# Proportional interleaving against list scheduling by a cost model, in the projection stage of a hybrid encoder block

**Trace summary.** How to read it: one execution, slowest core, us unless ns; L and a number is a source line. 1 busy time by engine, 2 the same in 40 slices (tenths; PEclk the granted TensorE clock), 3 DMA queues, 4 the chain that set the end, 5 groups by cost and what they waited for, 6 DMA issues and landing times. The chain is left out here.

```text
span 3855.1 us, 42353 instructions; the slowest of 8 cores (3828.6 to 3855.1 us)
## 1 busy us (share of the span) xinstructions
PE 3018.4 (78%) x14088; PEld 1301.2 (34%) x14088; DVE 1059.7 (27%) x1749; ACT 1419.1 (37%) x2598; POOL 70.7 (2%) x135
## 2 busy tenths in 40 slices
PE   4999999999445555554367788888749999999999
PEld 2444444444212222221122222222224444444444
DVE  1222222222134444446322111111112222222222
ACT  1111111111035555554256777887412221222221
POOL 3000000000000000000000000000030000000000
PEclk9999999999767777787599999999969999999999
DMA  9501111101341111112621110110194001110111
GB/s 168 111 33 34 66 66 66 50 25 53 106 107 39 57 48 48 48 48 57 117 67 56 45 56 34 34 45 25 52 180 104 33 33 66 66 43 24 66 61 44
DMA packets 95938, 239.00 MB, mean 62 GB/s; under 512 B 11840, under 2 KB 41792, under 8 KB 95040
## 3 DMA queue, kind: packets, MB, share of 16 engines
q1 hardware_dynamic: 76864, 196.20, 16.1%
q0 software_dynamic: 18864, 40.10, 6.7%
HBM read 206.36 MB, written 69.99 MB: 72 GB/s over the span
## 5 line engine op out<-in xcount | busy, mean ns | idle before, releaser
L142 ACT ACTIVATE B_PT<-B_pS 128x512 bf16<-128x512 f32 (+3 forms) x1152 | 558.8, 561 | 114.5 <-PE B_pS L167 107.6
L167 PE MATMUL B_pO<-B_PT,B_Vst 128*128 128x512 bf16 (+3 forms) x1152 | 423.7, 372 | 142.7 <-ACT B_PT L142 135.4
L167 PE MATMUL B_pS<-B_qc,B_Kst 128*128 128x512 bf16 (+3 forms) x1152 | 411.4, 375 | 83.2 <-DMA B_qc<-qTd 83.2
L142 ACT ACT_TABLE_LOAD x150 | 192.4, 1283 | 532.6 <-DMA B_xin<-x1s 107.6
L167 PE MATMUL C_pa<-C_hT,C_W 128*128 128x512 bf16 x1408 | 345.7, 390 | 26.9 <-DVE C_hT L145 24.5
L167 PE MATMUL A_pa<-A_hT,A_W 128*128 128x512 bf16 x1408 | 334.3, 380 | 28.2 <-DMA A_W<-f1w 15.2
L167 PE MATMUL C_pb<-C_hT,C_W 128*128 128x512 bf16 x1408 | 336.5, 382 | 0.0
L167 PE MATMUL A_pb<-A_hT,A_W 128*128 128x512 bf16 x1408 | 333.7, 380 | 0.0
L167 PE MATMUL A_py<-A_W,A_aT 128*128 128x512 bf16 x1408 | 308.6, 379 | 7.6 <-DVE A_aT L145 7.6
L167 PE MATMUL C_py<-C_W,C_aT 128*128 128x512 bf16 x1408 | 308.6, 379 | 7.6 <-DVE C_aT L145 7.6
L142 ACT ACTIVATE C_sil<-C_pa 128x512 f32<-128x512 f32 x176 | 105.2, 598 | 474.1 <-PE C_pa L167 474.0
(11 more groups left out here) (120 smaller groups left out, 2322.4 us busy)
## 6 DMA issues: line engine op xcount, KB each, us to landing
A_xin<-x SPq DMA_DIRECT2D x32, 512.0 KB, 4.7
A_xres<-x SPq DMA_DIRECT2D x32, 512.0 KB, 5.4
x1s<-A_xres SPq DMA_DIRECT2D x32, 512.0 KB, 3.0
B_xin<-x1s SPq DMA_DIRECT2D x32, 512.0 KB, 4.9
B_xres<-x1s SPq DMA_DIRECT2D x32, 512.0 KB, 4.0
x2s<-B_xres SPq DMA_DIRECT2D x32, 512.0 KB, 2.9
C_xin<-x2s SPq DMA_DIRECT2D x32, 512.0 KB, 4.8
C_xres<-x2s SPq DMA_DIRECT2D x32, 512.0 KB, 5.4
```

The lines of the kernel that those rows point to most:

```text
L142: return self.op("act", lambda e: e.activation(out=out, in_=in_, func=func, **kw), rd, wr, extra)
L167: fns.append((lambda o, l, r, st, sp: (lambda e: e.matmul(o, lhsT=l, rhs=r, start=st, stop=sp)))(o, l, r, st, sp))
```

**Old kernel.**

- time, median of 2 runs: 3852.2 us
- profiled execution, slowest core (cores 3828.6 to 3855.1): span 3855.1 us
- TensorE matmul busy: 3018.4 us (78%)
- ScalarE busy: 1419.1 us (37%)
- VectorE busy: 1059.7 us (27%)
- ScalarE table loads, whole kernel: 150, 192.4 us
- window 1150 to 1200 us, inside B1: TensorE, VectorE, ScalarE busy: 26.46, 22.25, 30.19 us of 50
- granted TensorE clock in that window: 0.73

**Computes.**

```python
x = x + 0.5 * swiglu(rmsnorm(x, g1), w1, w3, w2)            # phase A
z = rmsnorm(x, gm) @ w_in                                   # 2568 columns
u, v_s, q, k, v_a, f = split(z)                             # 512 each, f: 8
v = layernorm(gelu(v_s)); y_a = gelu(u) * (W_s @ v + b_s)   # 128-row blocks, W_s masked
y_b = causal_softmax(q k^T / 8 + F[t] - F[s]) v_a           # F = cumsum(log_sigmoid(f + b_f))
x = x + (group_rmsnorm(concat[y_a, y_b]) * g) @ w_out       # phases B0 to B2
x = rmsnorm(x + 0.5 * swiglu_2(rmsnorm(x, g2)), gf)         # phase C
```

**Change tried.** play() no longer orders by fraction. It keeps, per engine, a modelled time at which the engine is free, and per buffer the modelled end of its last write and of its last reads. At each turn it takes, among the heads of the lists, the operation that can start earliest (ties go to the list that comes first), and advances the model by a fixed cost per engine: TensorE 0.22 us a matmul, ScalarE 0.7, VectorE 0.62, and 0.3 us for a hop between engines. Some small operations carry a cost of their own, through a new argument of the helpers. The order within a list stays.

```diff
 class Buf:
     def __init__(self):
         self.w = {}
         self.r = {}
+        self.tw = 0.0
+        self.tr = 0.0
+        self.weng = None
...
+    COST = {"pe": 0.22, "act": 0.7, "dve": 0.62, "pool": 1.0, "sp": 0.05}
+    HOP = 0.3
+
     def play(self, lists):
-        items = []
-        for li, L in enumerate(lists):
-            n = len(L)
-            for i, it in enumerate(L):
-                items.append(((i + 0.5) / n, li, i, it))
-        items.sort(key=lambda t: (t[0], t[1], t[2]))
-        for _, _, _, (kind, a, kw) in items:
+        idx = [0] * len(lists)
+        tf = self.__dict__.setdefault("tfree", {})
+        while True:
+            best = None
+            for li, L in enumerate(lists):
+                if idx[li] >= len(L):
+                    continue
+                kind, a, kw = L[idx[li]]
+                eng = a[0]
+                t = tf.get(eng, 0.0)
+                for b in kw["rd"]:
+                    t = max(t, b.tw + (self.HOP if b.weng != eng else 0.05))
+                for b in kw["wr"]:
+                    t = max(t, b.tw + (self.HOP if b.weng != eng else 0.05), b.tr + self.HOP)
+                if best is None or t < best[0] - 1e-9:
+                    best = (t, li)
+            if best is None:
+                break
+            t, li = best
+            kind, a, kw = lists[li][idx[li]]
+            idx[li] += 1
+            eng = a[0]
+            cost = kw.pop("cost", None)
             if kind == "op":
+                fns = a[1]
+                nf = len(fns) if isinstance(fns, (list, tuple)) else 1
+                dur = cost if cost is not None else (self.COST[eng] * nf + (0.06 if eng == "pe" else 0.0))
+                end = t + dur
+                tf[eng] = end
                 self.op(*a, **kw)
             else:
+                tf[eng] = t + 0.05
+                end = t + 2.5
                 self.dma(*a, **kw)
+            for b in kw["rd"]:
+                b.tr = max(b.tr, end)
+            for b in kw["wr"]:
+                b.tw = end
+                b.tr = 0.0
+                b.weng = eng if kind == "op" else "dma"
...
-            P.act(st["sdv"][:, gc], st["var"][:, gc], AF.Sqrt, rd=[N.b_c], wr=bs, bias=N.eps[:, 0:1])
+            P.act(st["sdv"][:, gc], st["var"][:, gc], AF.Sqrt, rd=[N.b_c], wr=bs, bias=N.eps[:, 0:1], cost=0.25)
...
-            P.act(gsd[:, g, :], gss[:, g, :], AF.Sqrt, rd=[N.b_c], wr=bs, scale=1.0 / 64, bias=N.eps[:, 0:1])
+            P.act(gsd[:, g, :], gss[:, g, :], AF.Sqrt, rd=[N.b_c], wr=bs, scale=1.0 / 64, bias=N.eps[:, 0:1], cost=0.25)
...
```

More of the change, by code:

```diff
@@ L96, in play, with op @@
                 self.op(*a, **kw)
             else:
+                tf[eng] = t + 0.05
+                end = t + 2.5
                 self.dma(*a, **kw)
-    def op(self, eng, fns, rd=(), wr=(), extra=()):
+            for b in kw["rd"]:
[4 more added lines that the diff above has]
+                b.weng = eng if kind == "op" else "dma"
+    def op(self, eng, fns, rd=(), wr=(), extra=(), cost=None):
         if self.rec is not None:
-            self.rec.append(("op", (eng, fns), dict(rd=list(rd), wr=list(wr), extra=list(extra))))
+            self.rec.append(("op", (eng, fns), dict(rd=list(rd), wr=list(wr), extra=list(extra), cost=cost)))
@@ L139, in dma, with act @@
         return tok
[L141 to L147, removed]
+    def act(self, out, in_, func, rd=(), wr=(), extra=(), cost=None, **kw):
+        return self.op("act", lambda e: e.activation(out=out, in_=in_, func=func, **kw), rd, wr, extra, cost)
@@ L148, in ts, with tt @@
+    def tt(self, eng, out, in0, in1, op, rd=(), wr=(), extra=(), cost=None):
+        return self.op(eng, lambda e: e.tensor_tensor(out=out, in0=in0, in1=in1, op=op), rd, wr, extra, cost)
+    def ts(self, eng, out, in0, s1, s2, op0, op1=None, rd=(), wr=(), extra=(), cost=None):
         if op1 is None:
-            return self.op(eng, lambda e: e.tensor_scalar(out=out, in0=in0, scalar1=s1, scalar2=None, op0=op0), rd, wr, extra)
-        return self.op(eng, lambda e: e.tensor_scalar(out=out, in0=in0, scalar1=s1, scalar2=s2, op0=op0, op1=op1), rd, wr, extra)
@@ L152, in stt @@
-    def stt(self, out, in0, scalar, in1, op0, op1, rd=(), wr=(), extra=(), **kw):
-        return self.op("dve", lambda e: e.scalar_tensor_tensor(out=out, in0=in0, scalar=scalar, in1=in1, op0=op0, op1=op1, **kw), rd, wr, extra)
+            return self.op(eng, lambda e: e.tensor_scalar(out=out, in0=in0, scalar1=s1, scalar2=None, op0=op0), rd, wr, extra, cost)
+        return self.op(eng, lambda e: e.tensor_scalar(out=out, in0=in0, scalar1=s1, scalar2=s2, op0=op0, op1=op1), rd, wr, extra, cost)
@@ L155, in copy, with stt, recip @@
+    def stt(self, out, in0, scalar, in1, op0, op1, rd=(), wr=(), extra=(), cost=None, **kw):
+        return self.op("dve", lambda e: e.scalar_tensor_tensor(out=out, in0=in0, scalar=scalar, in1=in1, op0=op0, op1=op1, **kw), rd, wr, extra, cost)
     def copy(self, eng, out, in_, rd=(), wr=(), extra=()):
         return self.op(eng, lambda e: e.tensor_copy(out=out, in_=in_), rd, wr, extra)
-    def recip(self, out, in_, rd=(), wr=(), extra=()):
-        return self.op("dve", lambda e: e.reciprocal(out=out, in_=in_), rd, wr, extra)
+    def recip(self, out, in_, rd=(), wr=(), extra=(), cost=0.2):
+        return self.op("dve", lambda e: e.reciprocal(out=out, in_=in_), rd, wr, extra, cost)
@@ L245, in norm @@
         bst = [self.b_stc[sl]]
-        P.act(self.std[:, g:g + 1], self.ssq[:, g:g + 1], AF.Sqrt, rd=[self.b_hbf[sl], self.b_c], wr=bst, scale=1.0 / D, bias=self.eps[:, 0:1])
+        P.act(self.std[:, g:g + 1], self.ssq[:, g:g + 1], AF.Sqrt, rd=[self.b_hbf[sl], self.b_c], wr=bst, scale=1.0 / D, bias=self.eps[:, 0:1], cost=0.3)
         P.recip(self.rstd[:, g:g + 1], self.std[:, g:g + 1], wr=bst)
@@ L552, in sgu1b @@
             P.act(tmpV[w][:, :], gv[w][:, :], AF.Square, rd=[b_gv[w]], wr=[b_tmpV[w]] + bs, accum_out=st["vssq"][:, gc])
-            P.ts("dve", st["mu"][:, gc], st["vsum"][:, gc], 1.0 / 512, None, ALU.mult, wr=bs)
-            P.tt("dve", st["m2"][:, gc], st["mu"][:, gc], st["mu"][:, gc], ALU.mult, wr=bs)
-            P.stt(st["var"][:, gc], st["vssq"][:, gc], 1.0 / 512, st["m2"][:, gc], ALU.mult, ALU.subtract, wr=bs)
-            P.act(st["sdv"][:, gc], st["var"][:, gc], AF.Sqrt, rd=[N.b_c], wr=bs, bias=N.eps[:, 0:1])
+            P.ts("dve", st["mu"][:, gc], st["vsum"][:, gc], 1.0 / 512, None, ALU.mult, wr=bs, cost=0.25)
+            P.tt("dve", st["m2"][:, gc], st["mu"][:, gc], st["mu"][:, gc], ALU.mult, wr=bs, cost=0.25)
+            P.stt(st["var"][:, gc], st["vssq"][:, gc], 1.0 / 512, st["m2"][:, gc], ALU.mult, ALU.subtract, wr=bs, cost=0.25)
+            P.act(st["sdv"][:, gc], st["var"][:, gc], AF.Sqrt, rd=[N.b_c], wr=bs, bias=N.eps[:, 0:1], cost=0.25)
             P.recip(st["rstdv"][:, gc], st["sdv"][:, gc], wr=bs)
-            P.stt(st["nmr"][:, gc], st["mu"][:, gc], -1.0, st["rstdv"][:, gc], ALU.mult, ALU.mult, wr=bs)
+            P.stt(st["nmr"][:, gc], st["mu"][:, gc], -1.0, st["rstdv"][:, gc], ALU.mult, ALU.mult, wr=bs, cost=0.25)
             P.act(nbf[w][:, :, :], v3(gv[w]), AF.Identity, rd=[b_gv[w]] + bs, wr=[b_nbf[w]],
```

**After the run.** The edit saved 0.51% of the run time.

The kernel takes 3840.9 us after the change and 3860.8 us before it (medians of 31 and 30 runs); the ratio is 0.9949 (95% interval 0.9934 to 0.9964), a gain of 0.51% or 20 us. The medians hold slower runs, in which the cores of one die were granted a lower clock; this ratio, and every ratio and time behind it, leaves such runs out.

A forecast was written before the change was run, and what follows sets the result against it. No engine was taken as full in the projection stage; a loop from B_nbf through TensorE to the gelu, with table loads, bound it. 1.28 plus about 0.6 us, 1.9 us x 32 = 60 us, gave 3792 us, range 3730 to 3852.

The forecast's parts named there:

- A gain of 60 us, likeliest time 3792 us: Projection stage: 1.9 us saved in each of 32 steps, 60 us; chance 0.28 of faster by over 2%, 0.66 within 2%.
- a loop from B_nbf over TensorE to the gelu: Plain step: ScalarE's late B_nbf holds TensorE's B_pM, then B_pA and the gelu follow; B_nbf comes again after 14.47 us.
- 1.28 us a step from table loads, two saved in every second step: ScalarE, projection stage: steps alternate between four and two table loads, giving 1.28 us per step.
- the step that was worked out as the two-load one: Every second step: variance root and group root both come before the first sigmoid, leaving two table loads; B_nbf moves to mid-step.
- three hand-worked steps: The new rule worked for three steps of the projection stage, giving an order that alternates between four and two loads.
- A load is worth its full 1.28 us: ScalarE's table loads, 1283 ns each, counted in full within the step's loop: 109 loads, 139.8 us in about 30 steps.
- 0.6 us a step from the broken wait of B_pM for B_nbf: TensorE's 135.8 us wait breaks as B_nbf moves mid-step, saving about half of ScalarE's 1.32 us idle before the gelu.
- 32 steps alike: Projection stage, one step per 128-row subtile: the saving of 1.9 us per step was multiplied by all 32 steps.
- TensorE's wait for B_hT there stay at 67.5 us: Query projection: its wait for B_hT stays, because the transpose and its eviction remain last in their list.
- The way to slower, scattered roots: Loads priced at nothing, roots may scatter among sigmoids: two more loads a step, 82 us, 3934 us; chance 0.06 slower by over 2%.
- no instruction added: Projection stage: the change only reorders each engine's work, so only waits and table loads matter.

**Why the prediction had the direction and not the size.**

A chunk has one long first step, with the projections, and three plain steps. B_gv is the gelu's output that the layer norm reads, the norm is the one ahead of the next projections, and the root is that norm's square root on ScalarE.

The main cause of the measured 0.51%: in two of a chunk's three plain steps the new rule lets the norm's square run on ScalarE while B_gv is not yet written, and puts the layer norm's square, which needs B_gv, behind the root. That root is on the loop of the step: through B_rstd and B_hbf, which stand in VectorE's queue ahead of the gelu's first operation, it sets when the next sigmoid can run. In a chunk's first plain step the root starts 3.04 us after the step before has run its last sigmoid, for 4.72 before, and the step takes 12.6 us for 14.46. With the layer norm's square alone put back at the head of ScalarE's step, the root came 4.71 us after the sigmoid, the three plain steps of a chunk went from 40.1 to 43.9 us (43.4 before the change), each by what its root came later, and the kernel took 3853.0 and 3854.3 us, as before the change.

- *A gain of 60 us, likeliest time 3792 us.* Faster was right and the time lies inside the range; the size was three times too large. The stage became 26 us shorter, the kernel 20 us. That the direction came out was luck: the forecast rested on fewer table loads and on a loop from B_nbf over TensorE to the gelu. The loads rose, and the loop that set the step ran over the norm's root and VectorE.
- *1.28 us a step from table loads, two saved in every second step: 41 of the 60 us.* This step failed. The loads rose from 109 to 118 in the stretch compared (1150 us to 1790 before and 1770 after), 150 to 158 in the whole kernel; in chunks 1 to 6 every plain step kept its four. In the step that was worked out as the two-load one, the layer norm's root did move ahead of the first sigmoid, but the rule, for which a load costs nothing, left the group norm's root between the sigmoids with a load on each side. The order repeats with the chunk and does not alternate; three hand-worked steps were too thin a base.
- *A load is worth its full 1.28 us.* Not quite. With the layer norm's and the group norm's lists both moved early by hand, so that every plain step has the forecast two loads, the step took 13.09 us, for 15.07 with the layer norm's list alone early: 1.97 us for two loads, with the group norm's other operations moved as well. Yet against the kernel before this order gave 1.4 us a step and 0.36% in all; even over all 32 steps 1.4 us are 46 us, so by this order the 60 us were out of reach. The Trainium skill, "ScalarE: Activation LUTs", section "What ACT_TABLE_LOAD costs", gives about 1283 ns for a load and a drain of about 1380 ns more for every switch. The traces agree on the load, 1283 ns in the mean, and show no such drain: where ScalarE had no wait, from 1150 to 1790 us in the kernels before and after, a load starts at most 0.08 us after the instruction ahead of it has ended, and the next instruction 0.01 or 0.02 us after the load. Its section "Table sets: the hidden batching unit" says to batch calls by set; the hand-built order agrees, with 38 loads fewer than with the layer norm's list alone early, and faster.
- *0.6 us a step from the broken wait of B_pM for B_nbf.* This step failed too. The wait did fall, from 135.8 to 29.8 us, but a wait of B_pT for B_yn of 123.6 us took its place, and neither set the step. ScalarE's idle time at B_pA, through which they reach the gelu, fell with it from 14.9 to 2.8 us, but that was not what the step waited for: in the plain steps of chunks 1 to 6 before, the gelu's square was done 0.59 us or more ahead of the moment at which VectorE, busy behind the root, took it up. Moving the layer norm's list early, B_nbf with it, made the kernel 0.55% slower; putting the B_pA matmuls ahead of B_pM alone made it 0.52% slower. B_nbf matters in another way, as 0.8 us of ScalarE ahead of the norm's square: with it forced to the end of each step, where the rule then also put the layer norm's square ahead of the root, the gain fell to 0.30%.
- *32 steps alike.* Of chunks 1 to 6 only the plain steps shortened. Their six first steps, which are long by their projections, did not (45.84 to 45.75 us in the mean). The prediction had TensorE's wait for B_hT there stay at 67.5 us; it fell to 2.2 us, but to no use, since TensorE waited elsewhere in its queue instead and the projections started only 0.6 us sooner after the last sigmoid. With the new rule in the plain steps alone that wait was back, and the kernel kept 0.37%.
- *The way to slower, scattered roots.* It came about in small: eight more loads in the kernel, where the prediction had no instruction added. Six are in the first steps of chunks 1 to 6, which have four loads for three, since the layer norm's root now runs ahead of the forget gate's exponential and its table is gone when the norm needs it; two are in the last chunk. The first steps did not grow by it.

What is shown is that the place of one operation is needed for the gain. It is not enough by itself: added to the layer norm's early list it gave 0.2 us a step, since B_mu then held VectorE's queue, and 1.0 us once B_mu, B_m and B_var stood behind B_hbf. How the remaining 0.7 us between that order (14.10 us) and the kernel after (13.40 us) divides among the other moves was not separated; in that order the gelu's square, which waits for B_pA, ends as little as 0.10 us before VectorE uses it, so TensorE's order is one candidate.

**What to carry to other kernels.**

A large wait in the list is not yet the loop: follow one step round, from an operation to the same one in the next step, across the queues, and ask which operation holds a queue while something ready stands behind it. A wait that vanishes may only have moved to another place in the same queue, so look at when the work behind it starts. The scheduler of earliest starts found such a hold here without being told of it, but it optimizes only what it prices; where switching tables costs 1.28 us and its model says zero, the roots stay scattered. Multiply a saving per step only by the steps that have the wait.

**What the runs showed of the hardware beyond the expected.**

A table load did not hide in its activation's wait. In the kernel after, ScalarE is idle for 2.11 us until VectorE has done its work, then loads the table, then runs the sigmoid (its timeline, third plain step of a chunk):

```profile
1434.94 1.28 ACT L177 ACT_TABLE_LOAD   x1 [2.11 <-DVE B_var L188]
1436.23 0.63 ACT L177 ACTIVATE B_tmpU<-B_tmpU 128x512 f32<-128x512 f32 x1
```

So the load added its 1.28 us behind the wait, although the wait was longer. And a ready operation did not pass a waiting one: in the run with the norm's square first and B_mu still ahead of B_rstd, the norm's root was done at 1431.13 us, but the reciprocal that needed it started only at 1432.63, behind a 0.15 us operation that waited until 1431.85 for another square, and the two operations after that one. The Trainium skill, "PSUM — Partial Sum Buffer", section "Engine vs sequencer instructions", says that the queues of ScalarE and VectorE are strictly first in, first out; this trace agrees.
